# The order of two weight requests and of one expert's down product, at the start of each mixture-of-experts stage

## The edit

SP's loop over slots 0 to 3 is shifted by one: the down part of slot u is asked for behind the gate and up part of slot u+1, with the waits moved along with the requests. On TensorE and ScalarE the transpose, copy and down product of expert 1 stand between chunk 4 and chunk 5 instead of behind chunk 7. VectorE's order is as before.

```diff
@@ SyncE
-                for u in range(PARTED):
-                    sp.wait_ge(up_done, done + u + 1)
-                    part(SLOTS + u, u, 0, 2).then_inc(weights_loaded[u], 16)
-                    sp.wait_ge(down_done, done + u + 1)
-                    part(SLOTS + u, u, 2, 3).then_inc(down_part_loaded[u], 16)
+                for u in range(PARTED + 1):
+                    if u < PARTED:
+                        sp.wait_ge(up_done, done + u + 1)
+                        part(SLOTS + u, u, 0, 2).then_inc(weights_loaded[u], 16)
+                    if u >= 1:
+                        sp.wait_ge(down_done, done + u)
+                        part(SLOTS + u - 1, u - 1, 2, 3).then_inc(down_part_loaded[u - 1], 16)
@@ ScalarE
-                for c in range(CHUNKS):
+                for c in range(5):
                     chunk_half(c)
                 turn_hidden(base + 1)
+                for c in range(5, CHUNKS):
+                    chunk_half(c)
@@ TensorE
-                for c in range(CHUNKS):
+                for c in range(5):
                     turn_chunk(c)
                 down(1, 1)
+                for c in range(5, CHUNKS):
+                    turn_chunk(c)
                 up(FIRST, FIRST, 0)
```

## What the kernel has to compute

```python
g_prob = softmax(x2 @ w_group + b_group)
grp = argmax(g_prob)
top_p, top_i = top_k(softmax(e_logits_of_group), 2)
expert_id = grp * 8 + top_i
# for the rows of each expert e:
y = (silu(xb @ w_gate[e]) * (xb @ w_up[e])) @ w_down[e]
x = x + the two weighted y of each token
```

## Baseline

| | |
|---|---|
| time, median of 3 (lowest to highest) | 1628.82 us (1625.43 to 1629.88) |
| the profiled execution: time / span | 1631.93 us / 1630.2 us |
| TensorE busy in matmuls | 1437.2 us (88%) |
| VectorE, ScalarE, GpSimd busy | 607.3, 340.9, 248.9 us |
| chain that ended last: TensorE / DMA | 57% / 33% of the span |
| of it, DMA into the arena from `moe_w` | 32% |
| read from DRAM | 462.37 MB |
| granted TensorE clock, mean | 0.99 |

### Its profile

How to read it: one execution, slowest core, us unless ns; L and a number is a source line. 1 busy time by engine, 2 the same in 40 slices (tenths; PEclk the granted TensorE clock), 3 DMA queues, 4 the chain that set the end, 5 groups by cost and what they waited for, 6 DMA issues and landing times.

```text
span 1630.2 us, 24202 instructions
## 1 busy us (share of the span) xinstructions
PE 1437.2 (88%) x8999; PEld 900.5 (55%) x8999; DVE 607.3 (37%) x1523; ACT 340.9 (21%) x983; POOL 248.9 (15%) x293
## 2 busy tenths in 40 slices
PE   8999999999899988787778999999899977778785
PEld 3655466655566655555555555655566655555453
DVE  2145677742532222212123556423522222222225
ACT  2122377741110000000001345412100000000000
POOL 1122100000211111111112233000211111111112
PEclk9999999999999999999999999999999999999998
DMA  7115140026699999999999401473899999999997
GB/s 294 47 52 209 50 156 1 1 119 236 240 365 430 429 429 429 429 430 430 429 430 421 184 1 78 181 297 116 340 393 426 430 429 428 429 430 430 428 430 297
DMA packets 44661, 480.91 MB, mean 295 GB/s; under 512 B 11262, under 2 KB 11790, under 8 KB 24944
## 3 DMA queue, kind: packets, MB, share of 16 engines
q1 hardware_dynamic: 28144, 450.17, 66.0%
q0 software_dynamic: 15296, 25.61, 4.5%
q10 hardware_dynamic: 1152, 4.19, 0.6%
HBM read 462.37 MB, written 47.19 MB: 313 GB/s over the span
## 4 chain that ended last, share of the span: by engine, by line
PE 57%; DMA 33%; DVE 6%; issue 2%; ACT 1%; another core or an unknown queue 0%; POOL 0%; SPq 0%; DVEq 0%; ACTq 0%; POOLq 0%
DMA sb_arena<-moe_w 32%; PE ps L1187 12%; PE ps L1381 7%; PE ps L1602 7%; PE ps L1196 7%; PE ps L1708 2%; PE ps L1738 2%; PE ps L1723 2%; PE ps L1568 2%; PE ps L1428 2%; PE ps L1456 2%; PE ps L1452 1%; PE ps L1288 1%; PE ps L1509 1%; PE ps L1539 1%
## 5 line engine op out<-in xcount | busy, mean ns | idle before, releaser
L1187 PE MATMUL ps<-sb_arena,sb_x_block 128*64 128x256 f32 x4096 | 473.5, 384 | 89.2 <-DMA sb_arena<-moe_w 88.7
L1187 PEld LDWEIGHTS ps<-sb_arena,sb_x_block 128*64 128x64 f32 x4096 | 419.9, 197 | 196.4 <-issue 133.5
L1196 PE MATMUL ps<-sb_arena,sb_hidden_space 128*64 128x512 f32 x1024 | 247.9, 605 | 46.0 <-ACT sb_hidden_space L918 45.6
L788 POOL DMA_INDIRECT expert_rows<-sb_y_sb,sb_row_now x124 | 133.2, 1074 | 733.0 <-DVE sb_y_sb L1984 665.7
L1983 DVE COPY sb_row_now<-sb_row_of 128x1 uint32 (+1 forms) x124 | 19.1, 154 | 601.3 <-PE ps L1196 586.8
L918 ACT COPY sb_hidden_space<-ps 128x128 f32<-128x128 f32 x128 | 34.1, 267 | 762.6 <-PE ps L1262 757.0
L1196 PEld LDWEIGHTS ps<-sb_arena,sb_hidden_space 128*64 128x64 f32 x1024 | 62.1, 136 | 143.6 <-issue 73.7
L1381 PE MATMUL ps<-sb_sorted_rows,sb_arena 128*128 128x512 f32 x256 | 114.6, 594 | 2.1 <-DVE sb_arena L2226 1.3
L1994 DVE TENSOR_TENSOR sb_x_block<-sb_sorted_rows,sb_moe_gain 128x512 f32<-128x512 f32 x120 | 83.1, 693 | 23.2 <-issue 20.7
L1984 DVE COPY sb_y_sb<-ps 128x512 f32<-128x512 f32 x124 | 84.4, 681 | 0.0
L1381 PEld LDWEIGHTS ps<-sb_sorted_rows,sb_arena 128*128 128x128 f32 x256 | 46.9, 190 | 51.4 <-issue 48.8
(11 more groups left out here) (316 smaller groups left out, 1496.7 us busy)
## 6 DMA issues: line engine op xcount, KB each, us to landing
sb_arena<-moe_w SPq DMA_DIRECT2D x116, 3072.0 KB, 38.0
sb_arena<-moe_w SPq DMA_DIRECT2D x10, 2048.0 KB, 7.7
sb_arena<-moe_w SPq DMA_DIRECT2D x16, 1024.0 KB, 6.2
sb_sorted_rows<-nsa_w_group SPq DMA_DIRECT2D x2, 2048.0 KB, 13.3
sb_arena<-nsa_w_group SPq DMA_DIRECT2D x2, 2048.0 KB, 7.8
sb_sorted_rows<-nsa_w_out SPq DMA_DIRECT2D x1, 4096.0 KB, 12.1
kept_rows<-sb_arena SPq DMA_DIRECT2D x8, 512.0 KB, 4.6
token_rows<-sb_arena ACTq DMA_DIRECT2D x8, 512.0 KB, 2.6
```

The source lines that it names most:

```text
L788: pool.indirect_dma_start(out=ys_dram.rearrange("r (j n) -> (r j) n", j=2), out_offset=bass.IndirectOffsetOnAxis(ap=row_now[:, u:u + 1], a ...
L1187: last = nc.tensor.matmul(ps[j * BLOCK:(j + 1) * BLOCK, bank, 0:2 * P].rearrange("p (g n) -> p g n", g=2), x_rows[:, :, k], weights[:, 0:2 ...
L1196: last = nc.tensor.matmul(ps[j * BLOCK:(j + 1) * BLOCK, 2, :], hidT[:, c * BLOCK:(c + 1) * BLOCK], weights[:, 2, c * D + j * 512:c * D + ( ...
```

## Forecast, written ahead of the run

TensorE sets the pace at each stage's start, later the weight stream (7.3 us an expert); 2.6 us of open wait a layer, equal in both, makes 5.2 us, so 1634 us, 8 times in 10 between 1629.5 and 1640.

## On the chip

Change in run time: +0.67%.

The change makes the kernel slower: 1638.18 us (median of 6 runs, 1636.07 to 1641.05) against 1627.26 us for the kernel before (median of 6, 1625.43 to 1629.88). The ratio is 1.0067, 95% interval 1.0056 to 1.0078; on 1627.26 us that is 10.9 us, between 9.1 and 12.7. A ratio is taken over all runs of the two kernels, so it can differ a little from the quotient of the two medians. The profiled execution after took 1638.55 us with a span of 1636.8 us.

What follows compares the result with a forecast made beforehand.

Steps and rivals of the forecast that it cites:

- the end of a stage hangs on expert 11's request: Stage end: set by when gapless 3 MB requests begin; the first, expert 11's, waits for expert 4's down product.
- the earlier request for expert 8's gate and up brings nothing: SyncE's requests: no gain, as the DMA engines are full up to 460 us anyway (share 1.04).
- the later one for its down part: Expert 8's 1 MB, held behind expert 9's gate and up until expert 2's `up` ends; the gap after 461 us grows.
- expert 2 would start 2.6 us later in each layer: TensorE after the last chunk turns: 2.6 us to the dealt block stand open; expert 2 starts at about 464.7.
- the likeliest case: Whole kernel: only the open wait is paid, 2.6 us in each of two layers, 5.2 us, so 1634 us.
- The fall of the clock: Product behind the new gap (3.6 us): granted clock could return to 0.50, 3 us more a layer, about 1640 us.
- the gap might be hidden: Copies of chunks 5 to 7 start from an emptier queue, closed DMA gaps give 1 us a layer: about 1627 us.

Runs made afterwards that it cites:

- the first filler: The full change plus four identity matmuls, result unread, in TensorE's wait for expert 2's block: 1635.62 us against 1626.49 for the kernel before, ratio 1.0052.

## Looking back

### Why the prediction was right in its way and short in its size

The measured outcome is a loss of 10.9 us (interval 9.1 to 12.7), forecast at 5.2. The time of 1638.18 us lies in the upper part of the forecast range of 1629.5 to 1640. The main cause of the loss is the move of expert 1's down product ahead of chunks 5 to 7: that product had covered the last copy and the dealing of expert 2's block, and without it TensorE stands idle for 2.60 us (layer 0) and 2.33 us (layer 1) before expert 2's product. With TensorE's and ScalarE's order changed alone and the requests as before, the kernel took 1637.61 us against 1626.49 (ratio 1.0072, interval 1.0047 to 1.0096), which is the whole loss. The idle time is paid twice, once as itself and once through the clock that it brings down.

- That the end of a stage hangs on expert 11's request, and this on expert 4's down product: right. The request came 5.21 us later after expert 0's down product in layer 0 and 4.37 us in layer 1, 9.6 us in all, and a late product that waits for its weights then came 379.0 to 379.4 us after the request in either kernel and either layer.
- That the earlier request for expert 8's gate and up brings nothing, and the later one for its down part only makes idle DMA longer: right. With the requests alone reordered the DMA share at 460 to 465 us fell from 0.75 to 0.43, and the kernel took 1629.13 us against 1626.49 (the ratio over all runs was 1.0008, interval 0.9994 to 1.0022), and expert 11's request came 34.17 us after expert 0's down product, against 34.29 before.
- That expert 2 would start 2.6 us later in each layer, since its block needs 2.6 us after the last chunk turn: right in layer 0, slightly high in layer 1, where the open wait was 2.33 us. Counted from expert 0's down product it started 2.80 and 2.58 us later. With two filler matmuls in that wait, whose result nobody reads and which kept the clock at 1.00, the kernel took 1633.33 us against 1626.86, by the ratio over all runs 5.7 us more (interval 3.7 to 7.6), close to the 5.2 us forecast for the wait alone.
- That the wait would be all there is to pay in the likeliest case: this is the step that failed. The fall of the clock had been named, with "about 1640", but only as something that could happen, and the sum of 5.2 us had no term for it. It happened in both layers. The granted clock was 0.50 (1.2 GHz) at 465 to 470 us in layer 0, where it had been 1.00, and went through 0.50 again in layer 1, and the products of experts 2 and 3 took 9.60 us instead of 7.18 in layer 0 and 8.88 instead of 7.08 in layer 1: 4.2 us in these traces, where the forecast had put 3 us a layer on that case. The trace before held a warning: the clock had fallen to 0.50 by 435 us, at the very start of a wait of 3.05 us and behind one of 1.72 us, with little work between them (lines below). The wait that the change opened was about as long as these, though with more work in front of it, so the fall deserved more weight than a case on the side.
- That the gap might be hidden (the way to about 1627 us): it didn't happen. The block came as long after the last turn as before, because the copies had no backlog to lose: in layer 0 the last copy ended 0.73 us after the last turn in both kernels, and behind it came the same 1.13 us before the dealing began and 0.75 us for expert 2's half of it.

The lines of the trace before for the earlier fall of the clock:

```profile
433.29 0.35 PE L1245 MATMUL ps<-sb_sorted_rows 128*128 128x8 f16 x8 [1.72 <-DVE sb_sorted_rows L1860]
...
434.00:435.00 1.00, 0.61 (x2) 0.00 (x0) 0.00 (x0) 0.98 (x2) 0.76 (x1) 0.85 1.01 426
435.00:436.00 1.00, 0.00 (x0) 0.00 (x0) 0.00 (x0) 0.38 (x1) 0.69 (x2) 0.50 1.06 438
...
437.66 1.15 PE L1288 MATMUL ps<-sb_identity,sb_sorted_rows 64*128 64x64 f32 x16 [3.05 <-DMA sb_sorted_rows<-token_rows,sb_token_pair]
```

and those for the last copy, before and after:

```profile
459.44 0.69 DVE L2001 COPY sb_sorted_rows<-ps 128x512 f32<-128x512 f32 x1 [0.19 <-PE ps L1288]
...
462.44 0.69 DVE L2007 COPY sb_sorted_rows<-ps 128x512 f32<-128x512 f32 x1 [0.39 <-PE ps L1292]
```

The traces' 9.6 us lie inside the measured interval but below its middle of 10.9; whether anything else is in the difference stays open. In the pair of profiled executions the difference of the spans is only 6.6 us (1636.8 less 1630.2), because in its profiled execution the kernel before took 3.7 us more than the kernel after between the late product of layer 0 and the down product of expert 0 in layer 1, in code that the change doesn't touch. To the first turns of layer 1 it took 289.90 us against 287.64 (285.7 to 288.2 in the profiled executions of the other kernels), it then waited 0.47 us for expert 0's block, and the products of experts 0 and 1 took 8.13 us against 7.22, with a granted clock of 0.65 to 0.67 around them. Such places differ from run to run, so one pair of spans prices a change of this size badly, and the medians or the distance between two events inside the stage do it better.

### What to carry to other kernels

Before moving work forward, look at what it was covering: here expert 1's transpose and 1.94 us down product, in no hurry themselves, stood over the 2.6 us in which the last copy, a pause of VectorE and a dealing made the next block. Price an open wait on TensorE in both currencies, its own length and the slower product behind it, and try short filler that ends before the awaited tile is ready. Before closing a DMA gap, ask which wait releases the first large request behind it: here it was TensorE's, and a longer gap left that request where it was.

### What the runs showed of the hardware that was not expected

- Idle stretches of 2.60 and 2.33 us on TensorE, with busy work right before them, brought a lower granted clock (an average of 0.61 from 463 to 464 us, still inside the first, 0.50 at 465 to 470 us; 0.84 and 0.82 in the two stretches from 1180 us) and products 1.8 to 2.4 us slower. With only TensorE's and ScalarE's order changed they were 1.7 to 1.8 us slower (8.88 us in both layers). Idle stretches of 0.69 and 0.42 us behind 2 us of filler left it at 1.00, as the 0.58 us wait before each of expert 1's down products did.
- A DMA share of 0.03 at 10 GB/s for five microseconds, in a kernel that later runs for 300 us at 429 GB/s bound by its loads, left no cost in the trace: TensorE waited for no weight up to 560 us, and the late product came 379.38 us after the first 3 MB request, against 378.96 before.
- One filler matmul of 128 x 512 float32 stands as two records of the trace and took 0.93 us; reckoned by records it looks half as long, which made the first filler 1.1 us too long.
